# Dealing an expert's side products between its gate/up pairs, sorting x for the gathers, and loading x behind the fourth weight piece

## The edit

x is loaded on the sync queue only when the fourth of the eight k/v/q pieces has landed, and so is all that stands behind it on that queue; ScalarE's queue loads the gain behind its first piece instead of ahead of it. The normalised x is written in sorted order (a feature block of the gather is contiguous, where it was every second element of 256), and the router's transposes, weights and gain go by plain blocks of features. In an expert's step the bias now comes first, the gather after the first gate/up pair, the transposes of the activations with the first spread after the second pair, and the second spread with the transposes of the one-hot matrix after the third.

```diff
@@ small_table
+        g_ffn=pairs(v["norm_ffn_g"]), g_plain=cols(v["norm_ffn_g"], KT),
-        g_ffn=pairs(v["norm_ffn_g"]),
-        br=rows(v["router_b"]), wr=pairs(v["router_w"][0]))
+        br=rows(v["router_b"]), wr=v["router_w"][0].reshape(KT, P, E).transpose(1, 0, 2).reshape(P, -1))
@@ build
-        def feat(k):
-            return slice(2 * P * (k // 2) + k % 2, 2 * P * (k // 2 + 1), 2)
+        def by_rows(ap):
+            return ap.rearrange("p (q m i) -> p q i m", m=P, i=ROWS)      # ROWS = 2
+        def blocks(ap):
+            return ap.rearrange("p (q i m) -> p q i m", m=P, i=ROWS)
@@ sync
             for j in range(4):
                 sp.dma_start(xT[:, 2 * j:2 * j + 2, :], a["xT"][:, 2 * j:2 * j + 2, :]).then_inc(ld_xT[j], 16)
+            sp.wait_ge(kv_part[3], 16)
             sp.dma_start(h[:], a["x"].rearrange("(t p) d -> p t d", p=P)).then_inc(ld_x, 16)
@@ scalar
-            act.dma_start(gain[:], a["g_mix"]).then_inc(ld_gain, 16)
             for k in range(KT):
                 act.dma_start(start_weights(k), w_kv[:, k, 0:768]).then_inc(kv_part[k], 16)
+                if k == 0:
+                    act.dma_start(gain[:], a["g_mix"]).then_inc(ld_gain, 16)
@@ scalar, normalise
-                S.activation(xr[:, t, :], h[:, t, :], ACT.Copy, scale=sso[:, t:t + 1]).then_inc(xf_ready, 1)
+                S.activation(blocks(xr[:, t, :]), by_rows(h[:, t, :]), ACT.Copy, scale=sso[:, t:t + 1]).then_inc(xf_ready, 1)
@@ vector
-            V.tensor_tensor(wr, wr, spread_cols(g_ffn, KT, E), ALU.mult).then_inc(wr_ready, 1)
+            V.tensor_tensor(wr, wr, spread_cols(tab("g_plain"), KT, E), ALU.mult).then_inc(wr_ready, 1)
@@ tensor: transpose_h, the last transposes of h, gather, gather_one
-                ... h[:, t, feat(k)], xr[:, t, feat(k)]
+                ... h[:, t, js[k]], xr[:, t, js[k]]                        # js[k] = slice(k * P, (k + 1) * P)
@@ tensor, expert_step
-                if end < 2:
-                    pe.wait_ge(xg_sb, r * (E - 2) + g * UNROLL + (u + 1))
-                    if u % 2 == 0:
-                        pe.wait_ge(sel_ready, r * (E // 2) + g * (UNROLL // 2) + (u // 2 + 2))
-                    gather(4 * (u % 2))
-                pe.wait_ge(y_sb, n + 1)
-                pe.wait_ge(selT_sb, n + r + 1)
-                pe.wait_ge(add_sb, n * (2 * NT) + 1)
-                spread(0)
                 add_bias(n + 1)
                 pe.wait_ge(xg_sb, r * (E - 2) + g * UNROLL + (u + 1))
                 for k in range(KT):
+                    if k == 2 and end < 2:
+                        if u % 2 == 0:
+                            pe.wait_ge(sel_ready, r * (E // 2) + g * (UNROLL // 2) + (u // 2 + 2))
+                        gather(4 * (u % 2))
                     if k == 4:
                         transpose_act(n)
+                        pe.wait_ge(y_sb, n + 1)
+                        pe.wait_ge(selT_sb, n + r + 1)
+                        pe.wait_ge(add_sb, n * (2 * NT) + 1)
+                        spread(0)
+                        if end < 2:
+                            pe.wait_ge(xg_sb, r * (E - 2) + g * UNROLL + (u + 2))
+                    if k == 6:
                         pe.wait_ge(add_sb, n * (2 * NT) + 3)
                         spread(1)
                         pe.wait_ge(gsel_ready, n + 1)
                         transpose_gsel()
-                        if end < 2:
-                            pe.wait_ge(xg_sb, r * (E - 2) + g * UNROLL + (u + 2))
```

More of the change, by code:

```diff
@@ L49 @@
 SINGLES = 20
+ROWS = 2
 BIG = 2 * SLOT
@@ L71 @@
 TAB = {}
-for _name, _n in (("ident", P), ("tri", P), ("iota1", P), ("expert", E), ("g_ffn", KT),
+for _name, _n in (("ident", P), ("tri", P), ("iota1", P), ("expert", E), ("g_ffn", KT), ("g_plain", KT),
                   ("g_out", KT), ("g_q", 1), ("g_k", 1), ("sinks", HEADS), ("slope", HEADS), ("br", E), ("wr", KT * E)):
@@ L178, in pairs @@
     def pairs(a):
-        return a.reshape(KT // 2, P, 2, -1).transpose(1, 0, 2, 3).reshape(P, -1)
+        return a.reshape(KT // ROWS, P, ROWS, -1).transpose(1, 0, 2, 3).reshape(P, -1)
     f = np.float32
@@ L432, in _ @@
                              w_out[j]).then_inc(slot_full[pre_slot(c)], 16)
-            gu = a["w_gate_up"][0].rearrange("e (k p i) n -> e k p (i n)", p=P, i=2)
+            gu = a["w_gate_up"][0].rearrange("e (k p i) n -> e k p (i n)", p=P, i=ROWS)
             dn = a["w_down"][0].rearrange("e (j p i) n -> e j p (i n)", p=P, i=4)
@@ L1376, in transpose_h @@
                 pe.wait_ge(h_ready, 2 * t + q + 1)
-                transposes(bank[HT_BANKS[2 * t + q]], [h[:, t, feat(4 * q + j)] for j in range(4)]).then_inc(xfT_ps, 1)
+                transposes(bank[HT_BANKS[2 * t + q]], [h[:, t, js[4 * q + j]] for j in range(4)]).then_inc(xfT_ps, 1)
             def router_logits():
@@ L1466, in _ @@
                 pe.wait_ge(h_ready, 4 + i)
-                transposes(bank[HT_LAST[i]], [h[:, 1, feat(4 + 2 * i + j)] for j in range(2)]).then_inc(xfT_ps, 1)
+                transposes(bank[HT_LAST[i]], [h[:, 1, js[4 + 2 * i + j]] for j in range(2)]).then_inc(xfT_ps, 1)
             pe.wait_ge(ones_set, 1)
@@ L1487, in gather @@
                     for t in range(NT):
-                        ins = T.matmul(bank[4][:, k * P:(k + 1) * P], xr[:, t, feat(h0 + k)], sel[:, t, :],
+                        ins = T.matmul(bank[4][:, k * P:(k + 1) * P], xr[:, t, js[h0 + k]], sel[:, t, :],
                                        start=(t == 0), stop=(t == NT - 1))
@@ L1494, in gather_one @@
                 for t in range(NT):
-                    ins = T.matmul(bank[b][:, 0:P], xr[:, t, feat(k)], sel[:, t, :], start=(t == 0), stop=(t == NT - 1))
+                    ins = T.matmul(bank[b][:, 0:P], xr[:, t, js[k]], sel[:, t, :], start=(t == 0), stop=(t == NT - 1))
                 ins.then_inc(head_ps, 1)
```

## The computation

```python
xn = rms_norm(h, norm_mix_g)
proj = xn @ w_in                       # [1024 x 2816]: k/v/q of attention, q/k/v/gate of retention
mixed = concat([attn(proj), retention(proj)]) @ w_out
h = h + mixed
xf = rms_norm(h, norm_ffn_g)
logits = xf @ router_w + router_b      # top 4 of 32, softmax of the 4
for e in range(32):
    gu = xf @ w_gate_up[e] + b_gate_up[e]      # [1024 x 2048]
    gate, up = minimum(gu[:, :1024], 7), clip(gu[:, 1024:], -7, 7)
    y = ((up + 1) * gate * sigmoid(1.702 * gate)) @ w_down[e] + b_down[e]   # [1024 x 1024]
    moe += combine[:, e:e+1] * y
return (h + moe)[:, 64:]
```

## Where the time went without the edit

| | before |
|---|---|
| time, median of 3 runs | 1071.42 us (1070.97 to 1071.58) |
| the profiled execution | 1069.77 us, its span 1067.8 us |
| TensorE busy | 1010.9 us (95%) |
| VectorE, ScalarE, GpSimd busy | 281.6, 109.3, 31.9 us |
| moved by DMA | 425.47 MB, mean 398 GB/s |
| the chain that ended last | TensorE 56%, DMA 41% |

### Profiler output for the unedited kernel

One profiled execution on the slowest core, in us unless ns is written; L12 is line 12 of the kernel. 1 busy time (PEld: TensorE's weight loads), 2 busy tenths in 40 slices (PEclk: granted clock), 3 DMA queues, 4 the chain that ended last, 5 costly groups with the idle time before them and its releaser, 6 DMA issues.

```text
span 1067.8 us, 12310 instructions
## 1 busy us (share of the span) xinstructions
PE 1010.9 (95%) x4865; PEld 415.2 (39%) x4865; DVE 281.6 (26%) x631; ACT 109.3 (10%) x224; POOL 31.9 (3%) x31
## 2 busy tenths in 40 slices
PE   8999999999999999999999999999999999999997
PEld 5765454333333333333333333333333333333332
DVE  2342543222222222222122212221221222122222
ACT  2032131000000000000000000000000000000001
POOL 0610100000000000000000000000000000000000
PEclk9999999999999999999999999999999999999999
DMA  9943689999999999999999999999999999999996
GB/s 324 381 178 128 247 351 381 427 430 412 429 426 428 428 428 427 430 429 427 430 428 428 428 428 428 429 427 429 430 427 428 430 428 428 428 428 428 427 425 263
DMA packets 37865, 425.47 MB, mean 398 GB/s; under 512 B 4016, under 2 KB 4016, under 8 KB 13424
## 3 DMA queue, kind: packets, MB, share of 16 engines
q1 hardware_dynamic: 36544, 421.97, 94.4%
q10 hardware_dynamic: 1296, 3.15, 0.8%
HBM read 424.06 MB, written 1.05 MB: 398 GB/s over the span
## 4 chain that ended last, share of the span: by engine, by line
PE 56%; DMA 41%; SPq 1%; issue 0%; DVE 0%; ACTq 0%; ACT 0%; DVEq 0%
DMA ring<-in_w_down 40%; PE bank L1521 22%; PE bank L1540 11%; PE bank L1488 4%; PE bank L1501 3%; PE bank L1160 3%; PE bank L1125 3%; PE bank L1371 3%; DMA ring<-in_w_in 1%; PE bank L1455 1%; PE bank L1267 1%; PE bank L1533 1%; PE bank L1178 1%; PE bank L1168 1%; PE bank L1506 0%
## 5 line engine op out<-in xcount | busy, mean ns | idle before, releaser
L1521 PE MATMUL bank<-ring,xT 128*64 128x512 f32 x2048 | 453.1, 594 | 0.3 <-DMA ring<-in_w_gate_up 0.2
L1540 PE MATMUL bank<-ring,xT 128*64 128x512 f32 x992 | 223.5, 596 | 45.3 <-DMA ring<-in_w_down 45.3
L1521 PEld LDWEIGHTS bank<-ring,xT 128*64 128x64 f32 x2048 | 142.4, 137 | 267.0 <-issue 249.4
L1040 DVE TENSOR_TENSOR h<-h,bank 128x512 f32<-128x512 f32 x128 | 81.9, 681 | 259.8 <-PE bank L1501 259.8
L1540 PEld LDWEIGHTS bank<-ring,xT 128*64 128x64 f32 x992 | 67.9, 137 | 198.5 <-issue 118.4
L993 DVE TENSOR_TENSOR xT<-bank,table 128x512 f32<-128x512 f32 x30 | 20.7, 691 | 217.9 <-PE bank L1488 217.9
L1501 PE MATMUL bank<-area 64*128 64x512 f32 x256 | 72.0, 640 | 0.9 <-ACT area L688 0.9
L1026 DVE TENSOR_SCALAR area<-bank 128x512 f32<-128x512 f32 x32 | 22.1, 692 | 189.4 <-PE bank L1521 189.4
L1488 PEld LDWEIGHTS bank<-area,xr 128*128 128x128 f32 x480 | 58.8, 197 | 24.3 <-issue 24.3
L1488 PE MATMUL bank<-area,xr 128*128 128x128 f32 x480 | 64.6, 288 | 0.0
L684 ACT COPY xT<-bank 128x512 f32<-128x512 f32 x31 | 18.1, 585 | 328.4 <-PE bank L1533 328.4
(11 more groups left out here) (197 smaller groups left out, 429.4 us busy)
## 6 DMA issues: line engine op xcount, KB each, us to landing
ring<-in_w_gate_up SPq DMA_DIRECT2D x128, 2048.0 KB, 34.5
ring<-in_w_down SPq DMA_DIRECT2D x61, 2048.0 KB, 33.7
ring<-in_w_in SPq DMA_DIRECT2D x8, 1024.0 KB, 19.4
ring<-in_w_down SPq DMA_DIRECT2D x12, 512.0 KB, 13.9
ring<-in_w_out SPq DMA_DIRECT2D x4, 1024.0 KB, 14.6
ring<-in_w_in ACTq DMA_DIRECT2D x8, 384.0 KB, 10.8
ring<-in_mixer_table SPq DMA_DIRECT2D x1, 1136.0 KB, 21.6
xT<-in_xT SPq DMA_DIRECT2D x4, 272.0 KB, 4.6
```

Of the source, the lines that this page charges most:

```text
L1040: V.tensor_tensor(o, o, bank[b[j]][:], ALU.add).then_inc(add_sb, 1)
L1521: ins = T.matmul(bank[f][CAP * j:CAP * (j + 1), :], lhs, src[:, c0:c0 + 512], start=False, stop=(k == KT - 1))
L1540: ins = T.matmul(o[CAP * j:CAP * (j + 1), :], left[:, i, CAP * c:CAP * (c + 1)], src[:, i * D + j * 512:i * D + (j + 1) * 512], start=(c = ...
```

## On the chip

The kernel needs nearly the same time, 0.40% more.

| | after | before |
|---|---|---|
| time, median | 1075.28 us (1071.39 to 1076.96) | 1070.91 us (1069.62 to 1072.56) |
| ratio, 95% interval | 1.0040 (1.0033 to 1.0046) | |
| the profiled execution | 1076.52 us, span 1074.5 us | 1069.77 us, span 1067.8 us |
| TensorE busy | 1018.8 us | 1010.9 us |

The changed kernel is 0.40% slower, 4.3 us. A difference between two changed kernels is uncertain by about 1.2 us.

A forecast was written before the change was run, and what follows sets the result against it. The prediction took transfers to set the pace late, so only a weight stream starting earlier or losing less before 300 us moves the end: 1071.4 - 2.0 (start) - 1.4 (experts) = 1068.0 us, between 1065.2 and 1071.2.

The forecast's parts named there:

- The start: First loads: with x behind the fourth piece, the last four k/v/q pieces share the transfer engines with less; 2.0 us gained.
- the two waits that it named: TensorE's two longest waits for pieces at the start, 1.58 and 1.43 us, 3.0 together; 2.0 expected to go.
- it would land near its old time: x at the start: should land near 19.42 us, since the bytes ahead of it are those that moved before.
- The mixer behind is one chain on TensorE: Mixer after the start: as one TensorE chain, it should pass the 2.0 us to the ring's releases and the end.
- Dealt steps lose less of the stream: Expert steps, 180 to 300 us: 1.4 us taken back of 2.35 us of stream loss against 428 GB/s.
- The 3.7 us between gather and gate/up: Experts, before: from the gather's start at 172.23 to the next gate/up product at 175.92, with no piece released.
- The end moves only if the weight stream starts earlier or loses less before 300 us: Whole kernel: transfers pace 600 to 900 us, so an even order of TensorE's work is worth nothing there.
- The strongest way to slower: Held sync queue delivers x, table and mixer weights late; squares some 5 us later, about half reaching the end; 1074 us; slower 0.07.
- The sorted x: Sorted order of x: changes read strides, not the count of instructions; put at 0.

## Looking back

### Why the prediction was wrong

A small gain was forecast, 1068.0 us, and the change is 4.3 us slower (ratio 1.0040, 1.0033 to 1.0046). The main cause is shown: two expert steps in which the moved products had been covering a chain on VectorE. With only these two put back in the old order the changed kernel took 1068.24 us (ratio to before 0.9980, 0.9970 to 0.9989), 6.4 us less.

- **The start, forecast at 2.0 us: right in size, but one of the two waits that it named grew.** With the new order of the loads alone the kernel took 1068.66 us, ratio 0.9978, 2.4 us faster. The second projection begins at 30.04 us in place of 32.29, and the squares of x at 20.01 in place of 19.42, so x came only 0.6 us later; that it would land near its old time was right. The forecast took the gain from TensorE's two longest waits for pieces, 1.58 and 1.43 us. The first of them did not shrink: with the gain (the scale of x) loaded behind the first piece it grew to 2.34 us, and the first product started 0.76 us later. The work on the eight k/v/q pieces behind it then took 3.0 us less (13.9 in place of 16.9 us), more than the second wait of 1.43 us accounts for. That the two came to near 2.0 is in part luck. The Trainium skill, "DMA: Bandwidth & Descriptors", section "Issuing engines are not separate DMA queues", says that transfers issued from different engines end up on the same 16 DMA engines and interleave. This trace agrees: with x held back, the k/v/q pieces on ScalarE's queue land a median 7.4 us after issue, where it was 10.8.
- **"The mixer behind is one chain on TensorE", so that the start's gain reaches the end: right.** The experts' first product begins at 151.19 us in place of 153.67, and the loads alone gave 2.4 us at the end.
- **Dealt steps lose less of the stream, forecast at 1.4 us: this step failed, in sign.** It looked only at when pieces are released, and took the products ahead of the bias for movable at no cost. The 3.7 us between gather and gate/up that it read as time to be won were those of the first step, and there they can't be won: with gather and spread gone, the gate/up products stand apart for 3.4 us in place of 3.5, as the bias has to wait for VectorE, and the gather's 2 us come on top. In the 29 other steps the stream does get a little fuller (428 GB/s from 210 to 300 us in place of 425, 0.6 us). But with these dealt and x sorted, and the two costly steps not, the time is that of the loads alone as near as can be told, 1068.24 against 1068.66 us; the 1.4 us did not come there either. Whether the sorted x hides a small cost of these steps stays open.
- **"The end moves only if the weight stream starts earlier or loses less before 300 us": this failed too.** The larger part of the loss, 4.1 us, arises at 1040 us. The transfers do set the pace from 600 to 900 us, but behind the last wait for a gate/up piece (at 1030 us) TensorE sets the end, and the forecast had no term for the tail.
- **The first step costs 2.6 us.** In other steps the two down pieces, some 7 us of products, lie between the gate/up products and the next bias. Ahead of the first step there are none. The bias must wait until VectorE has read the last gate/up result, finished the activation and made the matrix that picks the bias (169.71 to 172.55 us). Gather and spread used to fill this time; now TensorE waits 2.94 us. No piece is released meanwhile, and the stream drops: with only this step put back the kernel took 1072.62 us (ratio to before 1.0016 in place of 1.0040), and the kernel that keeps this gap moves 388 GB/s from 170 to 210 us against 412 without it.
- **The step of the last expert but one costs 4.1 us.** A further gather there waits for VectorE to add the second spread and then make its one-hot matrix (1040.05 to 1043.07 us). The second spread was moved from one gate/up pair ahead of this gather to directly ahead of it; TensorE waits 2.75 us, and then runs slow. With only this step put back the kernel took 1070.63 us (ratio 1.0002). What follows is almost one chain on TensorE to the end.
- **Of these two costs, the clock makes about 1.8 us (uncertain by 1.2).** Behind the late gap the granted clock was 0.50 and 16 products took 5.15 us in place of 3.65. With idle products in both gaps the clock stayed at 1.00 behind them, the same 16 products took 3.65 us, and the kernel took 1073.59 us in place of 1075.28. The Trainium skill, "TensorE: Matmul & The Clock Gate", section "What's actually happening", tells of a gate that drops the array from 2.4 to 1.2 GHz after idle time, by how busy the array has lately been. These runs agree: keeping TensorE at work took the half clock away. An idle stretch did not bring it every time, though; the gap of 2.94 us was followed by half clock in one trace of three.
- **The strongest way to slower named the wrong place.** It had x and the tables landing late behind the held queue, for 1074 us. The time came near that figure, but the loads gave a gain, and the loss was in the steps that the forecast called harmless.
- **The sorted x, put at 0:** not run by itself. The steady gather went from 2.08 to 1.98 us for 16 products, 0.1 us in a step; together with the 29 dealt steps it made no difference that can be measured. With only the steps dealt, and neither the loads nor the sorted x, the kernel was 8.4 us slower (6.6 to 10.0), where 6.7 (the 4.3 of the whole change and the loads' 2.4) would fit an effect of 0; so a gain of some 1.7 us by the sorted x is not excluded.

Parts by ratio, of 1070.9 us: loads -2.4, first step +2.6, late step +4.1, sum +4.3; measured +4.3. Each step's part is uncertain by about 1.2 us, so that the sum fits to the tenth is chance.

### What to carry to other kernels

Before products are moved out of a place, read there what the other engines do in the meantime: a filler ahead of a dependent instruction is covering a wait that no row shows as long as it is covered. Do this for the first and last pass of a loop apart from the middle, since what hides the chain in the middle (here 7 us of down products) is missing there, and keep the old order in those passes. Then ask what the change still gives in the others: here nothing that the time shows, so the new loads alone were as good as the whole. A gap near the start reaches the end where a transfer stream behind it never rests, and one of 2 to 3 us on TensorE can cost half as much again by the clock.

### What the runs showed of the hardware

The same idle time of 2.94 us on TensorE was followed by a granted clock of 0.50 in one execution and of 1.00 in two others; the one of 2.75 to 2.76 us ahead of the late gather was followed by half clock three times out of three. The traces of all eight kernels hold 17 idle stretches of TensorE between 2.34 and 2.94 us (ahead of the first product, ahead of a down piece between 985 and 1021 us, and the two gaps above). Ten of them were followed by a granted clock of about half. With two idle stretches of 1.19 us each, behind seven small products, the clock did not fall. At the start the wait of 2.39 us had the clock at 0.50 from 8 to 10 us in the kernel with the loads alone, and at 1.00 in the kernel with idle products, with the same loads. So what an idle stretch costs differs between executions. That this is a part of the spread of these kernels (1071.39 to 1076.96 us for the changed one) is likely, but not shown.
